# Moving the second slot of the split weights to 64 bytes below a multiple of 1 KB in a two-layer decoder trunk

**Profile.** How to read it: one execution, slowest core, us unless ns; L and a number is a source line. 1 busy time by engine, 2 the same in 40 slices (tenths; PEclk the granted TensorE clock), 3 DMA queues, 4 the chain that set the end, 5 groups by cost and what they waited for, 6 DMA issues and landing times.

```text
span 1860.1 us, 28693 instructions
## 1 busy us (share of the span) xinstructions
PE 1783.5 (96%) x10848; PEld 1578.4 (85%) x10849; DVE 1537.3 (83%) x1434; ACT 1133.0 (61%) x954; POOL 190.6 (10%) x156
## 2 busy tenths in 40 slices
PE   2999999899999999988999999999999999999997
PEld 2999998799979999977888888888888888888886
DVE  6998866999557667767889898898898988988986
ACT  3444564533354554655767767767777677777774
POOL 0396001000005900000000000000000000000000
PEclk8999999999999999998999999999999999999999
DMA  9865544699635333443998989989999899898992
GB/s 379 355 237 193 176 137 164 240 383 368 238 116 182 137 136 137 159 155 136 378 371 331 369 339 369 378 329 367 362 349 372 331 375 376 330 371 343 353 373 104
DMA packets 72521, 525.30 MB, mean 282 GB/s; under 512 B 8112, under 2 KB 8240, under 8 KB 8704
## 3 DMA queue, kind: packets, MB, share of 16 engines
q1 hardware_dynamic: 72288, 524.03, 74.5%
q0 software_dynamic: 160, 0.23, 0.0%
HBM read 523.17 MB, written 1.05 MB: 282 GB/s over the span
## 4 chain that ended last, share of the span: by engine, by line
PE 55%; DVE 2%; ACT 0%; issue 0%; DVEq 0%; ACTq 0%
PE bank L1634 33%; PE bank L1649 16%; PE bank L1669 2%; PE bank L1659 1%; PE bank L1371 1%; PE bank L1342 1%; PE bank L1689 0%; PE bank L1690 0%; DVE arena L935 0%; DVE arena L939 0%; DVE arena L1058 0%; DVE arena L921 0%; DVE w_lo L870 0%; DVE arena L1050 0%; ACT w_hi L534 0%
## 5 line engine op out<-in xcount | busy, mean ns | idle before, releaser
L1119 DVE TENSOR_TENSOR w_lo<-raw,w_hi 128x2048 fp32r<-128x2048 f32 x224 | 510.1, 2292 | 86.3 <-ACT w_hi L744 86.3
L744 ACT ACTIVATE w_hi<-raw 128x2048 fp32r<-128x2048 f32 x224 | 428.6, 1917 | 98.9 <-PE bank L1649 70.4
L1371 PE MATMUL bank<-acts,w_hi 128*128 128x256 f32 x2080 | 373.1, 283 | 33.8 <-DVE acts L925 23.3
L1371 PEld LDWEIGHTS bank<-acts,w_hi 128*128 128x128 f32 x2080 | 320.9, 191 | 39.3 <-issue 26.8
L1634 PE MATMUL bank<-acts 128*128 128x512 f32 x1248 | 304.3, 393 | 0.0
L1634 PE MATMUL bank<-w_hi,acts 128*128 128x512 f32 x960 | 297.3, 391 | 1.5 <-DVE acts L1263 1.5
L1371 PE MATMUL bank<-acts,w_lo 128*128 128x256 f32 x1040 | 292.3, 281 | 0.0
L1119 DVE TENSOR_TENSOR acts<-raw,acts 128x2048 fp32r<-128x2048 f32 x112 | 256.2, 2288 | 20.3 <-ACT acts L744 20.2
L1634 PEld LDWEIGHTS bank<-acts 128*128 128x128 f32 x1248 | 231.3, 188 | 46.7
L744 ACT ACTIVATE acts<-raw 128x2048 fp32r<-128x2048 f32 x112 | 215.1, 1921 | 72.4 <-PE bank L1634 69.9
L1649 PE MATMUL bank<-w_hi,acts 128*128 128x512 f32 x832 | 256.1, 389 | 0.0
(11 more groups left out here) (236 smaller groups left out, 2127.7 us busy)
## 6 DMA issues: line engine op xcount, KB each, us to landing
raw<-in_experts SPq DMA_DIRECT2D x336, 1024.0 KB, 5.7
raw<-in_stream SPq DMA_DIRECT2D x161, 1024.0 KB, 6.1
arena<-in_x_t SPq DMA_DIRECT2D x1, 1024.0 KB, 12.0
out_t<-arena SPq DMA_DIRECT2D x2, 512.0 KB, 2.6
arena<-in_c_row SPq DMA_DIRECT2D x1, 512.0 KB, 4.9
arena<-in_vecs SPq DMA_DIRECT2D x1, 224.0 KB, 2.5
arena<-in_glr_w POOLq DMA_DIRECT2D x2, 64.0 KB, 4.3
arena<-in_a POOLq DMA_DIRECT2D x2, 32.0 KB, 4.5
```

Source lines behind the costliest of these rows:

```text
L744: act.activation(expert_hi[s], raw[:, slot, :], ACT.Copy).then_inc(hi_written, 1)
L1119: dve.tensor_tensor(expert_lo[s], raw[:, slot, :], f32(expert_hi[s]), ALU.subtract).then_inc(raw_taken, 1)
L1371: mm = pe.matmul(out[:, c, :], w[:, 256 * k + P * c:256 * k + P * c + P], (hi if high else lo)[:, k, :], start=(k == 0 and n == 0 and c == 0),
```

**Timings so far.**

| what | value |
|---|---|
| time, median of 3 | 1860.21 us (1860.17 to 1861.7) |
| profiled execution: own time / span | 1862.08 us / 1860.1 us |
| PE / weight load / DVE / ACT busy | 1783.5 / 1578.4 / 1537.3 / 1133.0 us |
| matmuls / weight loads in the trace | 10848 / 10849 |
| dense stage with its neighbours, 380 to 700 us: PE / DVE / ACT busy of 320 us | 316.97 / 226.04 / 142.69 us |
| expert stage, 1160 to 1500 us: PE / DVE / ACT busy of 340 us | 340.00 / 304.39 / 247.29 us |
| granted TensorE clock in both stretches | 1.00 |

**Computes.**

```python
for l in range(DEPTH):                                  # DEPTH = 2
    mod = (cond @ ada_w[l] + ada_b[l])[:, None, :]
    ...
    h = rms_norm(x, mix_pre_g[l]) * (1 + sc_m) + sh_m
    y = hybrid_mixer(h, w_in[l], ...)                   # w_in: 1024 x 7696, three branches, w_o
    x = x + g_m * rms_norm(y, mix_post_g[l])
    h = rms_norm(x, ffn_pre_g[l]) * (1 + sc_f) + sh_f
    if l % 2 == 0:
        y = swiglu(h, ffn_w_gate[j], ffn_w_up[j], ffn_w_down[j])     # D_FF = 2816
    else:
        y = moe_swiglu(h, router_w[j], moe_w_gate[j], moe_w_up[j], moe_w_down[j])   # 8 x 3584
    x = x + g_f * rms_norm(y, ffn_post_g[l])
```

**Change tried.** One tile, `w_split`, takes the place of `w_hi` and `w_lo`. Slot 0's `hi` and `lo` lie at its start, slot 1's `hi` and `lo` behind them after a gap of 240 words, so that slot 1 begins 64 bytes below a multiple of 1 KB (at 4336 words, 17 KB less 64 bytes). Before, both halves of slot 1 lay on such a multiple. The tile is 1 KB longer per partition than the two that it replaces, so all tiles behind it move by 1 KB. No instruction is added, removed or reordered.

```diff
         raw = sb("raw", [P, RAW, WORDS])
-        w_hi2 = sb("w_hi", [P, SPLIT, WORDS], F32R)
-        w_lo2 = sb("w_lo", [P, SPLIT, WORDS], F32R)
+        w2 = sb("w_split", [P, 2 * SPLIT * WORDS + 256], F32R)
+        hi_at = [0, SPLIT * WORDS + 256 - SHIFT]
+        w_hi2 = [w2[:, at:at + WORDS] for at in hi_at]
+        w_lo2 = [w2[:, at + WORDS:at + 2 * WORDS] for at in hi_at]
         ar = sb("arena", [P, A_END])
         acts = sb("acts", [P, 10240 + SHIFT], F32R)
-        w_hi = [w_hi2[:, 0, :], w_hi2[:, 1, :], acts[:, 4096:6144], acts[:, 6144:8192]]
-        w_lo = [w_lo2[:, 0, :], w_lo2[:, 1, :], acts[:, 8192:10240], acts[:, 8192:10240]]
+        w_hi = [w_hi2[0], w_hi2[1], acts[:, 4096:6144], acts[:, 6144:8192]]
+        w_lo = [w_lo2[0], w_lo2[1], acts[:, 8192:10240], acts[:, 8192:10240]]
         expert_hi, expert_lo = list(w_hi), list(w_lo)
         expert_hi[3], expert_lo[3] = acts[:, SHIFT + 6144:SHIFT + 8192], acts[:, SHIFT + 8192:SHIFT + 10240]
```

**Estimate beforehand.** The prediction took TensorE to bound the kernel wherever the moved slot is used. No work was added or removed, so the sum was 0 us on the path: 1859.8 us predicted, range 1853 to 1863.5.

**Outcome.** The kernel now needs 0.83% more time.

The changed kernel takes 1876.57 us (1874.62 to 1876.74), the kernel before 1860.7 us: a ratio of 1.0083, 95% interval 1.0069 to 1.0097. It is slower by 15.9 us (1876.57 - 1860.7), where no change was forecast.

What follows compares the result with a forecast made beforehand.

Steps and rivals of the forecast that it cites:

- That TensorE bounds the kernel and that VectorE's and ScalarE's times don't matter: Expert and dense stages: TensorE busy 340.00 of 340 and 316.97 of 320 us; a different split time hides behind matmuls.
- That the expert stage of the kernel before already tested the offset: Expert stage: units from slots 0 and 1 and from slot 3, 64 bytes above 1 KB multiples, all take 2.72 us.
- That a unit with both operands in one tile goes at 120 ns and one from the weight tiles at 118, "though both lie on multiples": Dense stage: 120 ns per matmul within `acts`, 118 ns from `w_hi` and `w_lo`; small differences between places exist.
- The slower ending that was named: Every stage: slot 1 at its odd offset pays 2.3 ns on 3616 matmuls, 8 us, ending at 1868 us; slower 0.11.
- The chances: Whole kernel: faster 0.18, same 0.71, slower 0.11.

**Why the prediction was wrong.**

The change made the kernel 15.9 us slower (ratio 1.0083) because it altered the distance, modulo 512 bytes, between the two operands that TensorE reads, the weights in slot 1 (one of the three buffers that take the units of weights in turn) and the activations, in every stage; TensorE bounds the kernel, so each slower matmul is paid in full. In the expert stage the distance of slot 1 went from 0 to -64 bytes and its matmuls from 226.7 to 233.3 ns; in the mixer and dense stages it went from +64 to 0 and the matmuls from 113.5 or 118 to 120 ns. Three runs show it: with slot 1 alone put back and the new layout kept, the kernel took 1859.76 us; with the expert activations (and slot 3) moved up by 64 bytes instead, and the slots 0 and 1 untouched, both of these slots went at 233.3 ns and the kernel took 1879.42 us; with the moved slot kept and the activations moved down along with it, its matmuls settled back to 226 or 227 ns by the end of each unit. In that last run the kernel still took 1876.97 us, because the units of the other two slots, now 64 bytes above the activations, became slower instead. That 512 bytes is a period, traces show: through a unit the matmuls lie at two distances 512 bytes apart, and in a settled unit they all go at one pace (226 or 227 ns from start to start, in the moved slot 233 or 234).

- **That TensorE bounds the kernel and that VectorE's and ScalarE's times don't matter** was right. VectorE's split of a unit took 2292 ns before and 2291 after, and TensorE stayed 340.00 us busy out of 340, with 1596 matmuls in place of 1613.
- **That the expert stage of the kernel before already tested the offset** was the step that failed. The forecast read 2.72 us a unit both from slots "on the multiple" and from a slot "64 bytes above" as proof that the offset is free. But that slot and the activations lie in a tile that itself begins 64 bytes below a multiple (the tile in front is 85 KB less 64 bytes long), so their 64 bytes brought them onto the multiple. All three slots had distance 0; the equal paces tested nothing.
- **That a unit with both operands in one tile goes at 120 ns and one from the weight tiles at 118, "though both lie on multiples"**, was the same error the other way round: these two did differ, at distance 0 and +64, and the 2.3 ns were the very effect. It stood in the forecast as an unexplained difference between places.
- **The slower ending that was named** (slot 1, at its odd offset, pays 2.3 ns on a third of the matmuls, 8 us, 1868 us) had the right place and direction, but put it down to the slot's own offset and not to its distance from the activations, and was mis-sized. The price is 6.7 ns in the expert stage, not 2.3: 112 units of slot 1 at 0.08 us more are 9.0 us, and the unit behind each takes 0.02 more, 2.2 us; measured from the first to the last expert matmul it was 10.6 us. Mixer and dense stages lose 0.10 us a unit where the pace was 118 ns and 0.31 where it was 113.5; with the slot moved in these stages alone the kernel took 1865.42 us, 5.2 us more than before (ratio 1.0027, 1.0016 to 1.0038). Together 10.6 + 5.2 = 15.8 us, against 15.9 measured.
- **The chances** held the slower ending least likely (0.11) and the range ended at 1863.5 us; both rested on the test that was none.

The Trainium skill, "SBUF — State Buffer", section "Who interferes with whom", gives TensorE two read ports, one for the moving operand and one for the weight load, calls them independent, and says that only the port pair shared by VectorE and GpSimd causes contention. By that rule alone no distance between the operands could matter and the time would have stayed at 1860 us; the traces disagree, with 226.7 against 233.3 ns at one clock. No run here shows what in the reads of the two operands makes one distance slower than another.

**What to carry to other kernels.**

When TensorE is the bound, look at the distance of the moving from the stationary operand modulo 512 bytes, by allocated address and not by index within a tile, before a tile is padded, shifted or resized. In this kernel 64 bytes were worth 3% of a 512-column matmul (226.7 to 233.3 ns) and 2 to 6% of a 256-column one (118 or 113.5 to 120 ns). Read the pace from the distance of the matmuls' starts, since busy share and modelled durations barely move (340.00 of 340 us in both). And before a trace is taken as having tested a change, work out that the two cases compared really differ in the thing that changes.

**What was not expected of the hardware.**

Paces measured at a granted clock of 1.00 (2.4 GHz), weights less activations in bytes:

| distance | 512 columns, weights moving | 256 columns, weights stationary |
|---|---|---|
| -64 | 233.3 ns | not run |
| 0 | 226.7 ns | 120.0 ns |
| +64 | about 228 to 230 ns | 113.5 or 118 ns |
| +512 | 226.7 ns | not run |
| +576 | not run | 118 ns |
| +128 | not run | 119 ns |

- The good distance is not the same in the two columns of the table: 0 beats +64 and -64 with 512 columns, +64 beats 0 with 256. This does not go by which operand the weights are. A few units of the mixer (line 1384) stream 256 columns of weights past stationary activations, and in the kernel before they too went at 5.76 us (120 ns) at distance 0 and 605.17 - 599.51 = 5.66 us (118 ns) at +64:

```profile
593.75 5.92 PE L1384 MATMUL bank<-acts 128*128 128x256 f32 x48
...
599.51 0.40 PE L1384 MATMUL bank<-w_hi,acts 128*128 128x256 f32 x2
...
605.17 0.28 PE L1371 MATMUL bank<-acts,w_hi 128*128 128x256 f32 x1
```

- The rhythm carries over: a unit at distance 0 took 2.74 us behind one at -64 and 2.77 us behind one at +64, instead of 2.72.
- At +64, the same slot ran at 113.5 ns in one unit of the mixer and at 118 ns in the dense stage of the same execution. The mixer's unit came directly behind another at +64 that had settled to 113 and 114 ns, those of the dense stage behind units at 120 or 118 ns; what picks between the two after a pause stays open.
- The Trainium skill, "TensorE: Matmul & The Clock Gate", section "Back-to-back issue gap", gives 518 cycles for 512 columns, about 216 ns at 2.4 GHz, as the gap of an isolated matmul, and about 131 ns for a sustained stream of weight loads and matmuls. The traces do not agree with the second figure: the best settled pace in these runs was 226.7 ns, each matmul with its own weight load.
